# Two plain pairs instead of four in each feed-forward stage, and two differences of x formed inside the first block pair

## What was changed

Only pairs 0 and 1 stay plain, both ahead of the first chunk. The chunks become 9 and 11 block pairs, and no plain pair stands behind the half out-projection. With them goes the following:

- The slots f = 4, 5 and 14, 15 are gone. The raw weights of f = 2, 3 go to a place of their own (`raw_h`, in h), so the first block pair's weights need not wait for those slots.
- Of the four sums of x, T3 and T2 are still formed ahead of the first product; T1 and T4 (needed by products 5 and 4) are formed inside the first block pair, with their splits on ACT and DVE.
- `plain(1)`, the glu of plain pair 1, stands in the first block pair on DVE.
- The last two additions of the half out-projection are formed among DVE's work for the first block pair of the second chunk. PE waits for them before products 1 and 7 of the second pair of that chunk.
- SP waits for `s4` of the pair before the one before as well, ahead of each load of a block pair's weights.

```diff
-PLAIN = (0, 1, 2, KH)
-CHUNKS = ((0, KH - 3), (KH - 3, FT - 4))
-NS = FT - len(PLAIN)
-OUT0, PLAIN1, OUT1 = 6, 14, 16
+PLAIN = 2
+CHUNKS = ((0, KH - PLAIN), (KH - PLAIN, FT - PLAIN))
+NS = FT - PLAIN
+OUT0, OUT1 = 2 * PLAIN, 2 * PLAIN + KD
...
-    T1, T3, T2, T4 = range(4)
+    T3, T2, T1, T4 = range(4)
...
+        IN_HOME = ((raw_h[:, 0, :], hi_c, low_c), (raw_h[:, 1, :], hi_c[:, 4 * T:], low_c[:, 4 * T:]))
...
-            where = None if f < 2 else home(0, 2) if f < 4 else home(8, 10) if f < OUT0 else OUT_HOME
+            where = None if f < 2 else IN_HOME if f < OUT0 else OUT_HOME
...  (SP, pair_in)
+                if i == 1:
+                    sync.wait_ge(w_used, ffn_slot(stages_ffn[fi], 1).n + 3)
                 if i in (0, 1):
-                    after = ffn_slot(stages_ffn[fi], 3 + 2 * i)
+                    after = ffn_slot(stages_ffn[fi], 1)
                 elif i in (CHUNKS[1][0], CHUNKS[1][0] + 1):
-                    after = ffn_slot(stages_ffn[fi], PLAIN1 + i - CHUNKS[1][0])
+                    after = ffn_slot(stages_ffn[fi], OUT1 - 2 + i % 2)
...
                     sync.wait_ge(lo_s[2], G - 1)
+                    sync.wait_ge(s4_done, G - 1)
...  (SP, first slots of the half out-projection)
-                        sync.wait_ge(lo_s[2], NS * fi + i1 - 1 + j)
+                        sync.wait_ge(lo_s[2], NS * fi + last_of(c, j) + 1)
...  (PE)
-                for f, bank in ((2, 2), (3, 3), (4, 6), (5, 7)):
+                for f, bank in ((2, 2), (3, 3)):
                     of_x_late(bank, fs(f))
                 seven(fi, *CHUNKS[0])
...
-                pe.wait_ge(glu_done, FT * fi + KH + 2)
-                for f in range(2):
-                    of_x(2 + f, fs(PLAIN1 + f))
                 seven(fi, *CHUNKS[1])
...  (ACT, seven)
                     for i in range(i0, i1):
                         split_hi(2, i)
+                        if i == i0 and early:
+                            early()
                         copy1(i)
+                        if i == i0 and later:
+                            later()
...
-                hi_t(T1)
                 hi_t(T3)
                 silu_plain(0, 0)
                 hi_t(T2)
-                hi_t(T4)
-                split(KD, fs(4))
-                silu_plain(1, 2)
-                split(KD, fs(5))
-                seven(*CHUNKS[0], 2, 6, 5, OUT0)
+                seven(*CHUNKS[0], OUT0 - 1, OUT0, (1, 2), lambda: hi_t(T1), lambda: hi_t(T4))
...  (DVE, seven)
+                    if i0 == 0:
+                        split_low(2, 0)
+                        t_sums(T1, T4)
+                        t_low(T1)
+                        s4(0)
+                        t_low(T4)
+                        split_low(0, 1)
+                        split_low(3, 0)
+                        plain(1, 3)
+                        s13(1)
+                        s2(1)
+                        split_low(1, 1)
+                    else:
+                        half_add(KD - 1)
+                    for i in range(max(i0, 1), i1):
                         if i > i0:
                             up_second(i - 1)
...
                 lo(2)
-                dve.tensor_tensor(tsum[T1][:], b11, b12, ALU.subtract).then_inc(t_sum, 1)
-                dve.tensor_tensor(tsum[T3][:], b22, b12, ALU.subtract).then_inc(t_sum, 1)
+                t_sums(T3, T2)
                 lo(3)
...
-                lo(4)
-                plain(1, 3)
                 s13(0)
                 s2(0)
-                lo(5)
-                seven(*CHUNKS[0], 2, 7)
-                for m in range(KD):
+                seven(*CHUNKS[0])
+                for m in range(KD - 2):
+                    half_add(m)
                 s13(CHUNKS[1][0])
                 s2(CHUNKS[1][0])
-                seven(*CHUNKS[1], 3, 3)
+                half_add(KD - 2)
+                seven(*CHUNKS[1])
```

More of the change, by code:

```diff
@@ L486, in plain @@
                 def plain(f):
-                    load(slot_of(a["w_in"], 2 * len(PLAIN) * fi + (f if f < OUT0 else f - KD)), KD, fs(f))
+                    load(slot_of(a["w_in"], OUT0 * fi + f), KD, fs(f))
                 def out(f):
[L490 to L495, removed]
+                    load(slot_of(a["w_out"], 2 * KD * fi + f - OUT0), KH, fs(f))
+                for f in range(begun, OUT0):
+                    if f == 2:
+                        sync.wait_ge(w_used, n0 + 2)
                     plain(f)
@@ L504, in ffn @@
                     for j in range(2):
[L505 removed]
+                        sync.wait_ge(lo_s[2], NS * fi + last_of(c, j) + 1)
                         out((OUT0, OUT1)[c] + j)
                     if c == 0:
[L508 removed]
+                        for f in range(OUT0 + 2, OUT1):
                             out(f)
[L510 to L511 removed]
                 if fi == 0:
@@ L1513, in hi_t, with seven @@
                     act.activation(tt[:, 0, n, :, :], tsum[n][:], ACT.Copy).then_inc(t_hi, 1)
-                def seven(i0, i1, plain, plain_bank, last_slot, outs_):
+                def seven(i0, i1, last_slot, outs_, plain=None, early=None, later=None):
                     def split_hi(g, i):
                         G, p = NS * fi + i, i % 2
-                        count = 16 * (NS // 2 * fi + i // 2 + 1)
+                        count = loads(fi, i)
                         if g in (0, 2):
@@ L1606, in ffn @@
                 hi_t(T2)
-                hi_t(T4)
-                split(KD, fs(4))
-                silu_plain(1, 2)
-                split(KD, fs(5))
-                seven(*CHUNKS[0], 2, 6, 5, OUT0)
+                seven(*CHUNKS[0], OUT0 - 1, OUT0, (1, 2), lambda: hi_t(T1), lambda: hi_t(T4))
                 for f in range(OUT0 + 2, OUT1):
-                    split(KD if f >= PLAIN1 else KH, fs(f))
-                seven(*CHUNKS[1], 3, 2, PLAIN1 + 1, OUT1)
+                    split(KH, fs(f))
+                seven(*CHUNKS[1], OUT1 - 1, OUT1)
                 if ln == 0:
@@ L2182, in h_low, with half_add, seven @@
                                       ALU.subtract).then_inc(h_done, 1)
-                def seven(i0, i1, n, bank):
+                def half_add(m):
+                    dve.wait_ge(w_used, fs(OUT0 + m).n + 3)
+                    dve.scalar_tensor_tensor(x[:, m, :], x[:, m, :], ALPHA, ps[:, 4 + m % 2, :], ALU.mult,
+                                             ALU.add).then_inc(half_out, 1)
+                def seven(i0, i1):
                     split_low(0, i0)
                     split_low(1, i0)
-                    for i in range(i0, i1):
+                    if i0 == 0:
[13 more added lines that the diff above has]
+                    for i in range(max(i0, 1), i1):
                         if i > i0:
@@ L2860, in _layout @@
            (v["ffn_a_w_in"][1], v["ffn_a_w_out"][1]), (v["ffn_b_w_in"][1], v["ffn_b_w_out"][1])]
-    pairs = [t for j in PLAIN for t in (j, FT + j)]
-    in_seven = [j for j in range(FT) if j not in PLAIN]
+    pairs = [t for j in range(PLAIN) for t in (j, FT + j)]
+    in_seven = list(range(PLAIN, FT))
     def quarters(w):
```

71 lines of the change are left out of this document (38 added, 33 removed).

## The computation

```python
D_MODEL, D_FF = 1024, 2816

def swiglu_ffn(x, w_in, w_out):
    gate, up = jnp.split(x @ w_in, 2, axis=-1)
    return (jax.nn.silu(gate) * up) @ w_out

for l in range(DEPTH):          # DEPTH = 2
    x = layer_norm(ALPHA * x + 0.5 * swiglu_ffn(x, ffn_a_w_in[l], ffn_a_w_out[l]), ...)
    x = layer_norm(ALPHA * x + mixer_l(x), ...)
    x = layer_norm(ALPHA * x + 0.5 * swiglu_ffn(x, ffn_b_w_in[l], ffn_b_w_out[l]), ...)
```

## Baseline

| | |
|---|---|
| median of three runs | 2403.46 us |
| the profiled execution | 2404.52 us, span 2402.7 us |
| PE busy | 2352.9 us (98%) |
| DVE busy | 1684.3 us (70%) |
| ACT busy | 1143.0 us (48%) |
| POOL busy | 610.1 us (25%) |
| DMA queues | 29.4% of 16 engines' time, 92 GB/s |

### Profiler output for the unedited kernel

The page is one execution under the profiler, slowest core; times in us unless marked ns, Lnnn a source line. Parts: engine busy times, 40 slices in busy tenths (PEclk is TensorE's granted clock), DMA queues, the critical chain, the costliest instruction groups (busy, mean ns, idle before and its releaser), DMA issues.

```text
span 2402.7 us, 39739 instructions
## 1 busy us (share of the span) xinstructions
PE 2352.9 (98%) x15724; PEld 2050.9 (85%) x15724; DVE 1684.3 (70%) x2200; ACT 1143.0 (48%) x1637; POOL 610.1 (25%) x318
## 2 busy tenths in 40 slices
PE   9999999999999999999999999999999999999997
PEld 8989977777778989988989988778787888998996
DVE  7817767998769818769718665698988547861857
ACT  5515527885446515535515434455454334551543
POOL 2040034001232040041040144333333334014013
PEclk9999999999999999999999999999999999999999
DMA  5323322232123323223223323222222222333322
GB/s 170 99 90 120 105 90 61 86 95 71 53 79 105 95 92 121 90 87 105 94 101 106 101 77 104 80 71 80 80 79 71 71 80 87 106 96 107 106 84 84
DMA packets 64847, 220.95 MB, mean 92 GB/s; under 512 B 11195, under 2 KB 15803, under 8 KB 64543
## 3 DMA queue, kind: packets, MB, share of 16 engines
q1 hardware_dynamic: 64670, 218.47, 28.9%
HBM read 216.35 MB, written 2.10 MB: 91 GB/s over the span
## 4 chain that ended last, share of the span: by engine, by line
PE 83%; DVE 11%; issue 2%; ACT 2%; POOL 1%; DMA 0%; SPq 0%; POOLq 0%; ACTq 0%; DVEq 0%
PE ps L702 13%; PE ps L704 13%; PE ps L703 13%; PE ps L882 10%; PE ps L881 10%; PE ps L880 10%; PE ps L690 3%; PE ps L684 3%; PE ps L685 3%; DVE sb_x L2337 1%; PE ps L1301 1%; DVE sb_Up L2630 1%; DVE sb_wl L2471 1%; DVE sb_x L2329 1%; DVE sb_x L2341 1%
## 5 line engine op out<-in xcount | busy, mean ns | idle before, releaser
L594 POOL TENSOR_TENSOR sb_low<-sb_src,sb_hi 128x1408 fp32r<-128x1408 f32 (+1 forms) x72 | 225.3, 3131 | 1095.0 <-ACT sb_hi L1476 1095.0
L594 POOL TENSOR_TENSOR sb_wl<-sb_raw,sb_wh 128x1024 fp32r<-128x1024 f32 x118 | 295.2, 2503 | 532.2 <-ACT sb_wh L1476 508.4
L2154 DVE TENSOR_TENSOR sb_low<-sb_src,sb_hi 128x1024 fp32r<-128x1024 f32 (+1 forms) x288 | 312.0, 1091 | 82.3 <-ACT sb_hi L1541 74.3
L1541 ACT ACTIVATE sb_hi<-sb_src 128x1024 fp32r<-128x1024 f32 (+1 forms) x288 | 270.1, 946 | 162.2 <-PE ps L882 86.3
L880 PE MATMUL ps<-sb_tt,sb_hi 128*128 128x256 f32 x1152 | 326.0, 283 | 0.0
L881 PE MATMUL ps<-sb_tt,sb_low 128*128 128x256 f32 x1152 | 326.0, 283 | 0.0
L882 PE MATMUL ps<-sb_tt,sb_hi 128*128 128x256 f32 x1152 | 326.0, 283 | 0.0
L1476 ACT ACTIVATE sb_hi<-sb_src 128x1408 fp32r<-128x1408 f32 (+1 forms) x88 | 113.2, 1289 | 339.7 <-PE ps L704 280.6
L1476 ACT ACTIVATE sb_wh<-sb_raw 128x1024 fp32r<-128x1024 f32 x143 | 151.3, 1058 | 255.5 <-PE ps L704 222.0
L702 PE MATMUL ps<-sb_xh,sb_wh 128*128 128x512 f32 x616 | 248.4, 403 | 0.5 <-DVE sb_rq L2716 0.5
L881 PE MATMUL ps<-sb_xh,sb_low 128*128 128x256 f32 x864 | 244.5, 283 | 0.0
(11 more groups left out here) (397 smaller groups left out, 5298.2 us busy)
## 6 DMA issues: line engine op xcount, KB each, us to landing
sb_src<-w_s SPq DMA_DIRECT2D x72, 768.0 KB, 4.2
sb_src<-w_out SPq DMA_DIRECT2D x64, 704.0 KB, 4.0
sb_raw<-w_od SPq DMA_DIRECT2D x80, 512.0 KB, 3.5
sb_raw<-w_ev SPq DMA_DIRECT2D x40, 512.0 KB, 3.6
sb_src<-w_s SPq DMA_DIRECT2D x72, 256.0 KB, 2.9
sb_src<-w_in SPq DMA_DIRECT2D x24, 512.0 KB, 3.6
sb_raw<-w_evo SPq DMA_DIRECT2D x8, 512.0 KB, 3.5
sb_raw<-w_odo SPq DMA_DIRECT2D x8, 512.0 KB, 3.4
```

What stands on the lines that cost most here:

```text
L594: pool.tensor_tensor(sl.wl[:, 0:n], sl.raw[:, 0:n], sl.wh[:, 0:n].bitcast(F32), ALU.subtract).then_inc(lo_done, 1)
L1541: act.activation(hi[:, lo_:hi_at, :], groups(i)[g], ACT.Copy).then_inc(hi_s[g], 1)
L2154: dve.tensor_tensor(low[:, a_:b_, :], groups(i)[g], hi[:, a_:b_, :].bitcast(F32), ALU.subtract).then_inc(lo_s[g], 1)
```

## A guess before measuring

PE, busy 98% of the span, was taken as the bound. Profiled 2404.5 + 16.8 (4 x (5.8 of waits - 1.6 saved)) + 4 for the clock = 2425.3, less 1.1 to the median: 2424 us, within 2413 to 2434.

## Measured

Run time went up by 0.93%.

The changed kernel takes 2426.11 us (median of six runs, 2423.59 to 2430.38), the kernel before, beside it, 2403.41 (six runs). The ratio is 1.0093, with an interval from 1.0084 to 1.0103: 0.9% slower. The prediction was 2424, within 2413 to 2434. The profiled execution of the changed kernel took 2423.59 us, with a span of 2421.7 against 2402.7.

The account below looks back on a forecast made before the run.

Parts of the forecast that it names:

- The price of a pair: Each stage: two plain pairs (10.88 us) become block pairs (10.08 us), 0.80 us less each, -1.60 us per stage.
- The first wait: First block pair, t = 0 at product 1's begin: product 6 starts at 5.1 instead of 2.88, waiting 2.2 us.
- The second: First block pair, same t = 0: product 3 starts at 15.9, waiting 3.5 us for DVE's `up_second`.
- The half out-projection, begin: Its first slot's load and split hold by 1.1 + 0.5 us; 0 to 1 us per stage, taken as nothing.
- The end: Half out-projection's end: first block pair's load holds by 0.8 us; 0 to 2 us per stage, taken as nothing.
- The clock: PE's clock falls in the two new waits: 1 us per stage taken, +4 us, with 0 and +11.4 as ends.
- the rule that the prediction cited from the Trainium skill: Rival at 0.2: the clock falls and is paid in every stage, 2420.2 + 11.4 = 2432 us.
- The cover did not hold: Rival at 0.08, the cover holds: two waits together below 1.6 us, only the matmul saving left, 2397 us at best.
- the half out-projection did not stall: Rival at 0.1, it stalls too: loads land 1 to 2 us later at both ends, +4 to +8, about 2430 us.

Follow-up runs that it names:

- the half change: Kernel before, with three plain pairs and all sums ahead of the first block pair, none behind the half out-projection: 2400.30 us, ratio 0.9983.
- the idle matmuls: Changed kernel with 16 unread matmuls ahead of product 6 and 24 ahead of product 3 of the first block pair: 2421.51 us, ratio 1.0071.
- the variant with all sums ahead: Changed kernel with all four sums of x formed ahead of the first block pair, still two plain pairs: 2414.62 us, ratio 1.0040.

## Looking back

### Why the prediction was right

**The price of a pair.** 0.80 us saved for each plain pair that becomes a block pair: the half change saved four of them, 3.2 expected, 3.9 measured, with an uncertainty of about 2.2 us either way by its interval. The traces give it more sharply: in the third stage the stretch between the two out-projections is 1370.71 - 1259.04 = 111.67 us before (a plain pair and ten block pairs) and 1385.89 - 1275.02 = 110.87 in the changed kernel (eleven block pairs).

**The first wait**, predicted at t = 5.1 behind `copy1`: measured 5.15. **The second**, predicted at t = 15.9 behind `up_second`: measured 15.94. Both waits together, 5.8 predicted, 5.96 measured with the clock up. The handovers and the list of DVE's steps carried these numbers: every step kept the duration it had before.

**The half out-projection, begin**, predicted to hold by 1.1 + 0.5: POOL's first low part ends at 1211.39 + 3.23 = 1214.62, PE begins at 1215.15. **The end**, predicted to hold by 0.8 us: it holds by 1.8. The low part of the eighth slot, the load, and the low part of group 1 that product 7 reads:

```profile
1261.78 3.22 POOL L605 TENSOR_TENSOR sb_low<-sb_src,sb_hi 128x1408 fp32r<-128x1408 f32 x1 [4.26 <-ACT sb_hi L1484]
```

```profile
1269.62 0.63 ACT L1548 ACTIVATE sb_hi<-sb_src 128x512 fp32r<-128x512 f32 x1 [7.91 <-DMA sb_src<-w_s]
```

```profile
1272.80 1.84 DVE L2158 TENSOR_TENSOR sb_low<-sb_src,sb_hi 128x512 fp32r<-128x512 f32 x2
```

The load landed 4.6 us after 1265.0, where the earlier trace rows gave 5.4 and the prediction took 6; the low part ends at 1274.64, and product 7 begins at 1276.45.

**The clock.** Predicted +1 us a stage between 0 and 2.85; the idle matmuls make it about 5 us in all, 1.2 a stage, and a paid fall is 1.48, half of the 2.85 that the prediction took. That a fall after the first wait would be swallowed by the second is what the trace shows. How it falls was wrong for this kernel: I read from the earlier trace rows that it falls inside a wait, 2.0 us after its begin. Here it fell when PE was at work again, at once or up to 1.3 us later, and stayed down for about 3.4 us; and by the row of the second stage 2.12 and 3.21 us of waiting can pass without a fall. Both kinds occur: in the second stage of the variant with all sums ahead it fell at 753.3, 2.0 us into a wait of 3.55.

```profile
753.00:754.00 1.00, 0.00 (x0) 0.00 (x0) 0.97 (x2) 0.00 (x0) 0.00 (x0) 0.66 0.00 0
```

```profile
754.88 0.55 PE L891 MATMUL ps<-sb_xh,sb_hi 128*128 128x256 f32 x1 [3.55 <-DVE sb_low L2160]
```

So that the predicted 1 us a stage came near is in part luck: a fall was cheaper than predicted, and the profiled execution paid for one in two of its four stages. By the rule that the prediction cited from the Trainium skill, "TensorE: Matmul & The Clock Gate", section "Why this matters for your kernels", every second wait would have paid, as the prediction read it, and no first wait would have lowered the clock; the trace differs (2.12 us were followed by a fall in three of four stages, 3.21 us by none), and the measurement decides. What decides in which stage it falls is open. Falls paid in all four stages would take the profiled 2423.59 to 2426.6, where four of the six runs lie (2425.77 to 2426.48); the slowest, 2430.38, has a lower mean granted clock than the others, 0.991 against 0.993, but where it lost the time was not recorded.

**The rivals.** The cover did not hold, the half out-projection did not stall. The change's other half alone was the version that gains, which the prediction did not weigh.

### What to carry to other kernels

Where one engine is always busy and another prepares its operands, count what the second has to do up to the first hard deadline, not its share of the span: DVE was idle 29% of it and 4 to 6 us short at one place in almost every stage. Here, work that was moved past such a place moved the wait; in three of the four stages no order that was run brought wait and extra below 4.1 us, while one longer, simpler piece of work on the busy engine, 0.80 us dearer, covered all of it. Test the two ends of such a change apart: one half alone took 4 us off, and the other half on top of it cost 26.

### What the runs showed of the hardware

- A pair with 12.5% fewer columns was only 7% shorter: 84 matmuls of 256 columns take 10.08 us, 48 of 512 columns 10.88.
- In the changed kernel waits of 1.8 to 3.2 us were followed by a lower granted clock in some stages and not in others, with nearly the same waits: 2.12 us in three of four, 1.86 in two, 1.84 and 3.21 not. It fell at the end of the wait or up to 1.3 us later, and PE worked for about 3.4 us at 1.2 GHz. In a wait of 3.55 us of another run it fell inside the wait. Idle matmuls in the waits kept it at 2.4 GHz in the first chunks of all three profiled executions that had them.
- Two sums of 128x1024 on GpSimd took 3.3 and 3.4 us beside DVE. A low part of that size on DVE came out 2.2 us longer there, a copy of 128x512 1.5 us longer.
